# Norm sums moved among the products of a triangular inverse, and the next projection's first weights requested earlier

### What does this kernel compute?

```python
# GDN, per head and chunk: a unit lower triangular system
lower = jnp.where(strict, jnp.einsum('bhntd,bhnsd->bhnts', kb, kc) * decay, 0.0)
a_mat = lower + jnp.eye(CHUNK, dtype=lower.dtype)
rhs = jnp.concatenate([vc * bc[..., None], kb * jnp.exp(G)[..., None]], axis=-1)
sol = lax.linalg.triangular_solve(a_mat, rhs, left_side=True, lower=True, unit_diagonal=True)
...
# GLA, behind its recurrence: per-head RMSNorm, gate
o_a = rmsnorm(o_a.transpose(0, 2, 1, 3), gla_g_out) * jax.nn.silu(gr...)
o_b = rmsnorm(o_b.transpose(0, 2, 1, 3), gdn_g_out) * jax.nn.silu(dz...)
o = jnp.concatenate([o_a.reshape(B, T, GLA_WIDTH), o_b.reshape(B, T, GDN_WIDTH)], axis=-1)
x = x + jnp.einsum('bte,ed->btd', o, w_out)
```

### What does the change do?

On TensorE two of the norm sums go ahead of the first left product, the third between that and its right product, and the fourth, behind `sample_rows`, to a place after the loop of levels. ScalarE's logarithms, its copy of the sample rows and its exponential (which turns the logarithms into factors) move to fitting places. SyncE no longer waits for the first half's inverse before it requests the first two pairs of `w_out` pieces; it still waits for `srow_done`.

```diff
             sp.wait_ge(srow_done, 1)
-            W(sp, "inv_ready", ready(LEVELS - 1, 0))
             for j in range(2):
                 load(sp, PH["w_out"], 0, j)
...
             for step in range(4, NB):
                 on_state(step)
+            W(pe, "norm_sq", 1)
+            W(pe, "gdn_lt", 3)
+            norm_sum(0)
+            norm_sum(1)
             left_product(2, 0)
+            norm_sum(2)
             right_product(2, 0)
             W(pe, "gdn_lt", 4)
             first_product(1)
-            W(pe, "norm_sq", 1)
-            for t in range(GH):
-                norm_sum(t)
-            sample_rows()
             for l in range(3, SQUARE_LEVELS + 1):
                 left_product(l, 0)
                 left_product(l - 1, 1)
                 right_product(l, 0)
                 right_product(l - 1, 1)
             left_of_blocks(0)
+            sample_rows()
+            norm_sum(3)
             left_product(SQUARE_LEVELS, 1)
             right_of_blocks(0)
             right_product(SQUARE_LEVELS, 1)
...
             act.activation(srow[:, :], ps[:, 1, 0:P], ACT.Copy).then_inc(rows_copied, 1)
+            log_taken(0)
+            log_taken(1)
             factor_kept(1)
-            for t in range(GH):
-                log_taken(t)
-            W(act, "gdn_sbc", 1)
-            act.activation(sbc[:, :], ps[:, 1, 0:320], ACT.Copy).then_inc(sx_copied, 1)
+            log_taken(2)
             for l in range(3, SQUARE_LEVELS + 1):
                 left_kept(l, 0)
                 left_kept(l - 1, 1)
-                if l == 3:
-                    W(act, "norm_rb", GH)
-                    act.activation(rstd_gla, rstd_gla, ACT.Exp, scale=-0.5).then_inc(N["norm_rb"], 1)
             small_spread(0)
             left_kept(SQUARE_LEVELS + 1, 0)
+            W(act, "gdn_sbc", 1)
+            act.activation(sbc[:, :], ps[:, 1, 0:320], ACT.Copy).then_inc(sx_copied, 1)
+            log_taken(3)
             left_kept(SQUARE_LEVELS, 1)
             rest_spread(0)
             small_spread(1)
             left_kept(LEVELS - 1, 0)
             left_kept(SQUARE_LEVELS + 1, 1)
             rest_spread(1)
+            W(act, "norm_rb", GH)
+            act.activation(rstd_gla, rstd_gla, ACT.Exp, scale=-0.5).then_inc(N["norm_rb"], 1)
             left_kept(LEVELS - 1, 1)
```

### What does the profiler show before the change?

The page is one execution under the profiler, slowest core; times in us unless marked ns, Lnnn a source line. Parts: engine busy times, 40 slices in busy tenths (PEclk is TensorE's granted clock), DMA queues, the critical chain, the costliest instruction groups (busy, mean ns, idle before and its releaser), DMA issues.

```text
span 1816.8 us, 34932 instructions
## 1 busy us (share of the span) xinstructions
PE 1775.2 (98%) x14223; PEld 1693.9 (93%) x14223; DVE 1090.7 (60%) x1501; ACT 763.9 (42%) x803; POOL 176.3 (10%) x179
## 2 busy tenths in 40 slices
PE   8999999999999999999999999999999999999997
PEld 6999999998999998787679999999999999999997
DVE  6888447755576676553356666665544666665443
ACT  6554545345633533343223444443333444433344
POOL 5000000001045100000015400000000000000231
PEclk9999999999899999999999999999999999999998
DMA  8455545461455678777936788885556888874553
GB/s 271 151 173 186 185 139 179 150 187 61 152 186 185 198 255 318 279 243 267 327 105 186 204 245 246 252 252 161 156 174 211 238 247 248 246 215 142 169 182 112
DMA packets 415130, 367.23 MB, mean 202 GB/s; under 512 B 11519, under 2 KB 374014, under 8 KB 414486
## 3 DMA queue, kind: packets, MB, share of 16 engines
q1 hardware_dynamic: 387368, 340.76, 60.7%
q10 hardware_dynamic: 27678, 25.26, 4.3%
HBM read 347.84 MB, written 18.35 MB: 202 GB/s over the span
## 4 chain that ended last, share of the span: by engine, by line
PE 90%; DVE 5%; ACT 2%; issue 1%; DMA 1%; POOL 0%; DVEq 0%; SPq 0%; ACTq 0%; POOLq 0%
PE ps L478 66%; PE ps L554 9%; PE ps L535 4%; DVE w_lo L457 2%; PE ps L1000 1%; PE ps L521 1%; ACT w_hi L450 1%; PE ps L1123 1%; PE ps L1486 1%; PE ps L1521 1%; DVE cacc L647 1%; DMA ring<-in_cache_mem_v_dram 1%; PE ps L1282 0%; PE ps L1530 0%; PE ps L1463 0%
## 5 line engine op out<-in xcount | busy, mean ns | idle before, releaser
L450 ACT ACTIVATE w_hi<-raw 128x2048 fp32r<-128x2048 f32 (+1 forms) x285 | 512.3, 1797 | 913.0 <-PE ps L478 724.1
L457 DVE TENSOR_TENSOR w_lo<-raw,w_hi 128x2048 fp32r<-128x2048 f32 (+1 forms) x285 | 620.3, 2177 | 300.3 <-ACT w_hi L450 297.1
L478 PE MATMUL ps<-act_hi,w_lo 128*128 128x264 f32 x2560 | 733.7, 287 | 6.1 <-DVE w_lo L457 4.1
L478 PE MATMUL ps<-act_lo,w_hi 128*128 128x264 f32 x2560 | 726.3, 284 | 0.0
L478 PE MATMUL ps<-act_hi,w_hi 128*128 128x264 f32 x2560 | 726.0, 284 | 0.0
L478 PEld LDWEIGHTS ps<-act_hi,w_lo 128*128 128x128 f32 x2560 | 482.7, 189 | 10.5 <-issue 3.9
L478 PEld LDWEIGHTS ps<-act_lo,w_hi 128*128 128x128 f32 x2560 | 483.0, 189 | 0.4
L478 PEld LDWEIGHTS ps<-act_hi,w_hi 128*128 128x128 f32 x2560 | 480.3, 188 | 0.0
L478 PE MATMUL ps<-ff_hi,w_lo 128*128 128x264 f32 x704 | 201.4, 286 | 0.0
L478 PE MATMUL ps<-ff_hi,w_hi 128*128 128x264 f32 x704 | 200.3, 285 | 0.0
L478 PE MATMUL ps<-ff_lo,w_hi 128*128 128x264 f32 x704 | 199.6, 284 | 0.0
(11 more groups left out here) (454 smaller groups left out, 1986.7 us busy)
## 6 DMA issues: line engine op xcount, KB each, us to landing
raw<-in_w_in_dram SPq DMA_DIRECT2D x56, 1024.0 KB, 7.5
raw<-in_ffn_w_gate_dram SPq DMA_DIRECT2D x44, 1024.0 KB, 5.8
raw<-in_ffn_w_up_dram SPq DMA_DIRECT2D x44, 1024.0 KB, 5.9
raw<-in_ffn_w_down_dram SPq DMA_DIRECT2D x32, 768.0 KB, 5.0
raw<-in_ffn_w_down_dram SPq DMA_DIRECT2D x32, 640.0 KB, 6.2
raw<-in_w_out_dram SPq DMA_DIRECT2D x16, 1024.0 KB, 6.7
raw<-in_xa_w_q_dram SPq DMA_DIRECT2D x16, 1024.0 KB, 6.8
raw<-in_xa_w_k_dram SPq DMA_DIRECT2D x16, 1024.0 KB, 7.5
```

The source lines that it names most:

```text
L450: act.activation(w_part(ph, w_hi[b]), raw_part(ph, r, half), ACT.Copy)\
L457: dve.tensor_tensor(w_part(ph, w_lo[b]), raw_part(ph, r, half), w_part(ph, w_hi[b]), ALU.subtract)\
L478: mm = pe.matmul(ps[:, acc(ph, u), 0:ph.cols], w[b][:, k, :], v[:, kk + k, 0:ph.cols], start=first and k == 0 and m == 0, stop=last and k ...
```

### How long did it take before?

| | |
|---|---|
| median of 3 runs | 1818.53 us (1818.2 to 1819.34) |
| the profiled execution | 1818.57 us, span 1816.8 us |
| TensorE busy in the span | 1775.2 us (98%) |
| VectorE, ScalarE, GpSimd busy | 1090.7, 763.9, 176.3 us |
| mean granted TensorE clock | 0.99 |
| chain that ended last, by engine | PE 90%, DVE 5%, ACT 2%, issue 1%, DMA 1% |

### Did it help?

Run time stayed within half a per cent, up by 0.25%.

| | before | after |
|---|---|---|
| median of 7 runs | 1818.2 us (1815.68 to 1819.34) | 1823.25 us (1821.58 to 1825.33) |
| the profiled execution, its span | 1818.57 us, 1816.8 us | 1824.01 us, 1822.3 us |
| TensorE busy | 1775.2 us | 1782.9 us |
| ratio, 95% interval | | 1.0025, 1.0015 to 1.0035 |

A forecast was written before the change was run, and what follows sets the result against it. TensorE's chain of small products, each waiting for VectorE's pick or ScalarE's copy, was taken to bound the stretch; 6.9 - 0.8 - 0.5 - 1.9 = 3.7 us saved, up to 3 more, forecast 1814.5 us, 8 in 10 between 1810 and 1821.5.

The forecast's parts named there:

- The sums fit into pauses ahead of the loop and free 6.9 us, less 0.8 and 0.5: Ahead of the loop: 6.9 us freed, 0.8 lost as three pairs delay first products, 0.5 to latency no longer covered.
- The remaining sum and the row products come back at 1.9 us: Behind the first half's last level: the fourth norm sum and the samples' row products cost about 1.9 us there.
- The levels run as before: In the loop of levels: no term of its own; the sum puts in no loss from a slower clock.
- the sum: Over the whole changed stretch: 6.9 - 0.8 - 0.5 - 1.9 = 3.7 us saved, up to 3 more if the clock holds.
- Asking for the weights early gives nothing: At the `w_out` requests: no gain, since ScalarE rounds the first weights at 480.48 with no idle time in front.
- The rival: Loop's first pauses: clock falls; two later levels lose some 6 us, moved sums 1.5; about 1822; slower by over 0.2%: 0.26.

### Why was the prediction wrong?

**The main cause.** The change takes 5.5 us off ahead of the fourth level of the inverse and loses more than that in the levels, because TensorE's granted clock stands at 0.50 through them: a level (a left and a right product for each half) takes 6.83 us instead of 4.21, and the stretch from the fourth level to the second half's last left product 18.58 us instead of 9.35. The median went from 1818.2 to 1823.25 us. In the kernel before, the clock had fallen as well, at 430.7 us behind pauses of 1.13 and 0.93 us, but it was back at 1.00 from 437.5 us, while the four sums ran, just ahead of the loop at 440.19. The change took the sums away from there.

The runs point to two ways in which the clock then comes down in the loop. The second is seen in traces; the first rests in part on times alone.

- *The start of the loop, without dense work and with pauses.* In the traced execution of the changed kernel TensorE idles for 0.63 us between 432 and 436, the clock falls at about 437, and no stop is seen. With the sums moved and the weights requested late, as before the change, half of ten executions took about 1824 us and half about 1815. The one of these that was traced, with the same pauses, kept the clock through the levels. With 0.96 us of unread dense products in the pauses as well, all ten took 1812.3 to 1816.8. Of the upper group there is no trace, so that the pauses set it off rests on its going away when they were filled, in executions on another chip. The filling added dense work and removed idle time together; which of the two counts was not separated.
- *A stop of TensorE under the early transfers.* With the pauses filled and all weights early the clock held, until TensorE stopped for 1.53 us amid equal products, released by nothing in the profile; then it fell, and the kernel took 1823.14 us. With the weights late it took 1815.69, with half of them early 1814.51 (both on another chip), and neither had the stop in its trace. With five more unread products the stop came ten products earlier, in both kernels behind the 3700th matmul since the start. A packet of the DMA queue that carries instructions began at 436.6 us with the weights late and at 439.5 us beside the full transfers, about 1 us ahead of the stop. That TensorE ran out of instructions fits all of this; the packets don't say whose instructions they carry, so this link is argued. The traced execution of the changed kernel, whose clock was down by then, had no stop beside the same transfers.

The two together would explain why none of seven executions of the changed kernel was fast, while half of ten were with the weights late. How many of the seven fell by which way is open, since one was traced: their mean clocks, 0.985 to 0.989, cover both those of the upper group (0.985 to 0.986) and those of the kernel with filled pauses and all weights early (0.987 to 0.989).

Point by point:

- *The sums fit into pauses ahead of the loop and free 6.9 us, less 0.8 and 0.5.* Right in kind: 5.6 us forecast up to the loop, 5.5 measured at the fourth level. The near match is in part luck: at the third level's right products it was 6.3 us, and 0.8 of them went when the clock fell there.
- *The remaining sum and the row products come back at 1.9 us.* Mis-sized: 3.93 us (453.95 to 457.88), at half clock.
- *The levels run as before.* This is the step that failed, and it was not written out as a term: the sum took over their full-clock times from a stretch that had dense sums right in front of it, and put nothing in for what the move does to the clock. It cost some 5.2 us (2.6 a level), and with the 2 us of the point above the 3.7 us of forecast gain turned into a loss.
- *Asking for the weights early gives nothing.* True in the kernel before: with the early request alone it took 1818.2 us, ratio 1.0001 (0.999 to 1.0012). It does not hold beside the moved sums: the loop starts 5 us sooner and then runs beside the transfers for longer, and with the pauses filled the early request took 1823.14 us against 1815.69. The step looked only at who waits for the weights, not at what else the transfers might hold up.
- *The rival (the clock falls in the loop's first pauses and small products don't lift it, about 1822 us).* It named the mechanism of the traced execution, its prices of 6 us for two levels and 1.5 for the moved sums stand beside 5.2 and 2.0 measured, and its time was within 1.3 us. It was held for less likely than the sum, though the trace of before already had the clock at 0.50 beside small products with TensorE busy throughout. The part of the early transfers is not in it.

The Trainium skill's page "TensorE: Matmul & The Clock Gate", section "A second HAM failure mode: psum-queue depth-cycling", tells of a kernel in which frequent short idle times between groups of matmuls made the clock swing. The trace agrees in part: 0.63 us of idle time stood ahead of a fall, but the same pauses in another kernel's trace had none behind them until 447.8 us, and that one came with TensorE busy throughout. In the Trainium skill's same page, "Part 1: The HAM clock gate (the "warmup" mystery)", the table of the two states has busy work bring the full clock back; here the trace does not agree: TensorE was busy 2.00 of 2 us, window after window, and the clock stayed at 0.50.

The Trainium skill's page "Runtime: NRT & Kernel Launch", section "Instruction fetch mechanics", says that each engine fetches its instructions through a DMA queue of its own, at a cost that is mostly hidden. The 1.53 us stop beside full DMA queues is a case in which, by this reading, it was not.

### What carries over to other kernels?

Before dense work is moved away from a chain of small products, take the chain's times at half clock as well as at full, and look whether the move opens pauses: here, filling them with 0.96 us of unread products and asking for only half of the weights early turned a loss of 0.25% into a gain of 0.23%. A load that nobody waits for need not be free: ask what else uses the DMA engines while it runs, perhaps an engine's instructions, above all beside loops of many short instructions. A stop marked "issue" within a group of equal instructions is a sign to look for; whether it keeps its place in the count of instructions when work is added ahead of it tells more. Where a stretch can fall to either clock, one execution or one profile says little; look at all times and their mean clocks.

### What did the runs show of the hardware that was not expected?

- At half clock, TensorE fully busy with products of 64 by 64 tiles didn't get the full clock back: 0.50 from about 437 to 454 us, and on to 471 us through the fourth sum, the row products and the levels behind. The same products held 1.00 from 440 to 454 us in the kernel before.
- With the sums moved and the weights late, the same products with the same idle times (1.54 and 1.83 us busy of 2) kept the clock through the levels in the traced execution; half of that kernel's executions took some 8 us more, at mean clocks of 0.985 to 0.986 against 0.991 to 0.993. The kernel before, too, took from 1814.56 to 1823.6 us in the runs beside the experiments.
- A fall can come without idle time right ahead of it: in that traced execution the clock fell at 447.8 us, with TensorE busy 2.00 of 2 us in every window since 436.
- Transfers of 4 MB at about 350 GB/s went with a stop of TensorE of 1.53 and 1.14 us that waits for nothing in the profile, in two kernels, both times behind the 3700th matmul. In the other two kernels with such transfers no stop was seen; in one the clock was already at 0.50, in the other the loop began only 2.5 us before their end. Transfers of 2 MB, ending near 436 us, went without a stop too.
